# Paired scores on row halves, a mixer norm through token columns, a result turned by TensorE, six stream places

### What is the reference?

```python
def stick_breaking(q, k, v, sb_bias, q_pos, k_pos):
    z = jnp.einsum('bqhd,bkhd->bhqk', q, k) * (HEAD_DIM_SB ** -0.5) + sb_bias[None, :, None, None]
    mask = k_pos[None, :] < q_pos[:, None]
    log_1mb = jnp.where(mask, jax.nn.log_sigmoid(-z), 0.0)
    suffix = lax.cumsum(log_1mb, axis=3, reverse=True) - log_1mb
    a = jnp.where(mask, jnp.exp(jax.nn.log_sigmoid(z) + suffix), 0.0)
    return jnp.einsum('bhqk,bkhd->bqhd', a, v)

q, k, v, u, vm = split_projection(rmsnorm(h, norm_mix_g), w_in)      # u, vm through gelu
o_sb, o_mlp = stick_breaking(q, k, v, ...), u * (causal(w_s) @ vm + b_s)   # 8 heads x 64, 8 groups x 64
h = h + concat(rmsnorm(o_sb, gn_sb), rmsnorm(o_mlp, gn_mlp)) @ w_out
gate, up = split(rmsnorm(h, norm_ffn_g) @ w_up)                      # D_FF 2816
h = h + (gelu(conv3(gate)) * up) @ w_down
h = h + sigmoid(rmsnorm(h, norm_ple_g) @ w_ple_gate) * (p_i @ w_ple_proj)
y = rmsnorm(h, final_norm_g)
# SEQ 2048, D_MODEL 1024, 8 decode streams of 4 tokens over 2048 cached keys
```

### What was edited?

- The low part of q is kept once per head, on that head's 64 rows. Scores of both heads of a pair are made together every second unit: the low-q matmuls of the two heads have 64 rows each and lie on the two row halves of the array; the high-q matmuls stay at 128 rows. The product of the two low parts is no longer made.
- The q, u and vm weights stream through six places; loads of u and vm are issued ahead of the k and v stores.
- The decode rows of v and vm take two 512-column matmuls per block in place of three; low and high rows lie beside each other and are added later.
- The mixer's mean of squares is taken by one-column matmuls into token columns, its root by GpSimd, and a matmul turns it back into a row. In the norms behind, TensorE or GpSimd sums the squares where VectorE reduced them, and one-element activations bring ScalarE's tables beforehand.
- In the last tile of units ScalarE alone copies the turned weights. The first gate and up blocks go side by side over k.
- The result is turned by TensorE, scaled per token, and stored as tokens; the decode tokens likewise in a store of their own.

```diff
+    STREAM = (4, 5, 0, 1, 2, 3, 0, 1, 2, 3, 0, 1)
...
+                    earlier = [m for m in range(Q0, n) if slot_of(m) == slot_of(n)]
+                    if earlier:
+                        sp.wait_ge(*q_or_u_used(earlier[-1]))
...
+            def decode_rows(out, n, k):
+                hi, lo = rows_of(n, k % 2)
+                if k == 0:
+                    nc.tensor.matmul(out[0:32 + DEC, :], x_dec[:, k, :], hi, start=True, stop=False)
+                last = nc.tensor.matmul(out[0:DEC, :], x_dec[:, k, 0:DEC], lo, start=False, stop=False)
+                if k > 0:
+                    last = nc.tensor.matmul(out[0:32 + DEC, :], x_dec[:, k, :], hi, start=False, stop=k == KD - 1)
...
             def scores(n):
-                pe.wait_ge(*((vm_done, n + 1) if n < 2 else (z_out, n - 1)))
+                pe.wait_ge(*((vm_done, 2) if n == 0 else (z_out, n)))
...
                 for i in range(2):
-                    nc.tensor.matmul(out, q_hi[:, p, e, tokens], held, start=True, stop=False)
-                    last = nc.tensor.matmul(out, q_lo[:, p, e, tokens], held, start=False, stop=j > 0)
+                    for e in range(2):
+                        rows = slice(HD * e, HD * e + HD)
+                        nc.tensor.matmul(bank[e][:, columns], q_lo[rows, p, tokens], keys[j % 2][rows, p, e, :], start=True, stop=False, tile_position=(HD * e, 0))
+                    for e in range(2):
+                        last = nc.tensor.matmul(bank[e][:, columns], q_hi[:, p, e, tokens], keys[j % 2][:, p, e, :], start=False, stop=j > 0)
...
-            def om_mean():
-                nc.tensor.matmul(bank[7][:, 0:N], mean[:, :], rs[:, 0:N], start=True, stop=True).then_inc(bank7_ready, 1)
+            def om_means():
+                for a, b, col in ((OWN0, OWN0 + P, 0), (OWN0 + P, OWN0 + OWN, 1), (0, HALO, 2), (OWN0 + OWN, N, 3)):
+                    for k in range(PAIRS):
+                        last = nc.tensor.matmul(bank[7][0:b - a, col:col + 1], sq_mlp[:, k, a:b], mean[:, 0:1], start=k == 0, stop=k == PAIRS - 1)
...
+            for which, total, blocks in ((1, rs, KD), (2, y_sum, KD - 2)):
+                for mt in range(1, blocks):
+                    nc.gpsimd.tensor_tensor(total[:, :], sq[:, 0, :] if mt == 1 else total[:, :], sq[:, mt, :], ALU.add).then_inc(h_sum, 1)
...
-            sum_h(1)
             dve.wait_ge(rows_kept, JF)
             inverse(1)
...
-                if mt == 2:
-                    pe.wait_ge(h_sum, 2)
+                if mt == 0:
+                    pe.wait_ge(h_sum, KD - 1)
                     nc.tensor.matmul(bank[7][:, 0:N], mean[:, :], rs[:, 0:N], start=True, stop=True).then_inc(h_mean, 1)
...
-            for mt in range(KD):
-                pe.wait_ge(h_sq, 2 * KD + mt + 1)
-                last = nc.tensor.matmul(bank[7][:, 0:N], mean[:, :], sq[:, mt, :], start=mt == 0, stop=mt == KD - 1)
+            for part, squares in enumerate((y_sum, sq[:, KD - 2, :], sq[:, KD - 1, :])):
+                for g in range(2):
+                    last = nc.tensor.matmul(bank[Y_MEAN_BANK[g]][:, 0:1], squares[:, OWN0 + g * P:OWN0 + (g + 1) * P], mean[:, 0:1], start=part == 0, stop=part == 2)
...
+            for half in range(2):
+                act.wait_ge(y_turned, half + 1)
+                nc.scalar.activation(y_tok[:, 0, half * BANK:(half + 1) * BANK], bank[Y_BANK[0][half]], ACT.Copy, scale=y_root[:, 0:1]).then_inc(y_done_act, 1)
```

More of the change, by code:

```diff
@@ L243, in build_program @@
     w_landed = [sem(f"w_landed{n}") for n in range(8)]
-    s_landed = [sem(f"s_landed{n}") for n in range(4)]
+    s_landed = [sem(f"s_landed{n}") for n in range(6)]
     x_own_landed = [sem(f"x_own_landed{n}") for n in range(4)]
@@ L308, in at_slot, with slot_of, q_or_u_used @@
         return next((name for name, s in slots.items() if s == slot), None)
+    STREAM = (4, 5, 0, 1, 2, 3, 0, 1, 2, 3, 0, 1)
+    def slot_of(n):
+        return STREAM[n - Q0]
     def own_loads(n):
-        return sum(m % 4 == n % 4 for m in range(Q0, n + 1))
+        return sum(slot_of(m) == slot_of(n) for m in range(Q0, n + 1))
+    def q_or_u_used(n):
+        if n < U0:
+            return (q_used, n - Q0 + 1) if n < U0 - 1 else (q_ready, 4)
+        return (u_used, n - U0 + 1) if n < VM0 - 1 else ready("u3")
     def b_landed(n):
@@ L355, in build_program, with turned_out, root_made @@
     BIASED = (2, 5, 7, 10)
-    OUT_BANK = (5, 6, 0, 1, 2, 3, 4, 5)
-    PROJ_BANK = [7] + [(JF - 4 + mt) % 4 for mt in range(4)]
+    OUT_BANK = (5, 6, 0, 1, 2, 3, 4, 7)
+    MAIN, UP = (5, 6, 2, 3), (0, 1, 4)
+    PROJ_BANK = [7] + [MAIN[(JF - 4 + mt) % 4] for mt in range(4)]
     PROJ_BANK += PROJ_BANK[0:3]
+    Y_BANK = ((UP[0], UP[1]), (UP[2], 7))
+    Y_DEC_BANK, Y_MEAN_BANK = MAIN[0], (MAIN[2], MAIN[3], MAIN[1])
     def block_in(b):
         return max(mt for mt in range(KD) if OUT_BANK[mt] == b)
+    def turned_out(n):
+        last_tile = UNITS - HEADS
+        if n >= last_tile:
+            return turned_out_act, last_tile // 2 + n - last_tile + 1
+        return (turned_out_dve if n % 2 else turned_out_act), n // 2 + 1
+    OM_ROOT = 4
+    def root_made(t):
+        return t + 1 if t < OM_ROOT - 1 else t + 2
     def unit(n):
@@ L414, in _ @@
             sp.dma_start(x_land[1][:, :, 0:TILE], x_tiles[0]).then_inc(x_landed[1], 16)
-            load_w(U0)
             load_rows(3)
+            for c in range(2):
+                load_w(U0 + c)
             load_rows(4)
-            for c in range(1, 4):
+            for c in range(2, 4):
                 load_w(U0 + c)
+            for c in range(4):
+                load_w(VM0 + c)
+            load_rows(5)
             sp.wait_ge(k_out, 4)
@@ L424, in _ @@
             sp.dma_start(v_out_d, v[0][:, :, :]).then_inc(kv_stored, 16)
-            sp.wait_ge(v_dec_done, 1)
+            sp.wait_ge(dec_added, 1)
             sp.dma_start(v_dec_out, v_dec[:, :]).then_inc(kv_stored, 16)
[L427 to L430, removed]
+            sp.wait_ge(vm_used, 3)
             sp.dma_start(ws[:, :, :], w_spatial).then_inc(mixer_loaded, 16)
@@ L567, in _ @@
                     carry_in(n + 1)
+                if n % 8 in (4, 5) and n // 8 + 2 < TILES:
+                    root_of(n // 8 + 2, n % 8 - 4)
                 weigh(n)
+                if n == 7:
+                    om_root()
+                if n == BANK7["few_sum1"] + 2:
+                    pool.wait_ge(*left("few_sum1"))
+                    nc.gpsimd.tensor_tensor(dec_rows[0][:, :, :], dec_rows[0][:, :, :], dec_rows[1][:, :, :], ALU.add).then_inc(few_added, 1)
                 if n == 5:
@@ L583, in _ @@
                             load(page + k)
+            for p in (1, 2):
+                pool.wait_ge(mix_squared, p + 2)
+                if p == 2:
+                    pool.wait_ge(mix_added, 1)
+                nc.gpsimd.tensor_tensor(sq[:, PAIRS, :], sq[:, 0 if p == 1 else PAIRS, :], sq[:, p, :], ALU.add).then_inc(mix_added, 1)
             for mt in range(KD):
@@ L671, in _ @@
                             last.then_inc(v_ready, 1)
-                    last = split(bank[4][0:DEC, :], *x_of(0, k, DEC0, N), *rows_of(V0 + c, kk), k == 0, k == KD - 1)
+            pe.wait_ge(x_dec_made, 3)
+            for k in range(KD):
+                last = decode_rows(bank[4], V0 + k // 2, k)
             last.then_inc(v_dec_ready, 1)
@@ L881, in few_merge @@
             def few_merge():
-                pe.wait_ge(*left("few_sum1"))
+                pe.wait_ge(few_added, 1)
                 for p in range(PAIRS):
-                    for part in range(2):
-                        last = nc.tensor.matmul(bank[7][:, DEC * p:DEC * p + DEC], dec_rows[part][:, 2 * p:2 * p + 2, :].rearrange("q h d -> q (h d)"),
-                                                consts[:, C_MERGE:C_MERGE + DEC], start=part == 0, stop=part == 1)
+                    last = nc.tensor.matmul(bank[7][:, DEC * p:DEC * p + DEC], dec_rows[0][:, 2 * p:2 * p + 2, :].rearrange("q h d -> q (h d)"),
+                                            consts[:, C_MERGE:C_MERGE + DEC], start=True, stop=True)
                 last.then_inc(bank7_ready, 1)
@@ L985, in _ @@
                 if n == UNITS:
+                    turns(n - 2)
+                    sb_half(4, (0,))
                     sb_half(0, (0,))
@@ L988, in _ @@
                 if n == UNITS + 1:
-                    sb_half(0, (1,))
-                    sb_half(1, (1,))
-                    for mt in range(2, 5):
-                        sb_half(mt, (0, 1))
+                    turns(n - 2)
+                    sb_half(2, (0, 1))
+                    for mt in (4, 0, 1):
+                        sb_half(mt, (1,))
+                    sb_half(3, (0, 1))
                 if n >= 4 and n % 2 == 0:
@@ L997, in _ @@
                 sb_half(mt, (2,))
+            pe.wait_ge(*left("halo_merge"))
+            pe.wait_ge(mix_added, 2)
+            nc.tensor.matmul(bank[7][:, 0:N], mean[:, :], sq[:, PAIRS, :], start=True, stop=False)
```

(104 more changed lines are left out.)

360 lines of the change are left out of this document (206 added, 154 removed).

### What does the profiler show before the change?

How to read it: one execution, slowest core, us unless ns; L and a number is a source line. 1 busy time by engine, 2 the same in 40 slices (tenths; PEclk the granted TensorE clock), 3 DMA queues, 4 the chain that set the end, 5 groups by cost and what they waited for, 6 DMA issues and landing times.

```text
span 676.8 us, 14534 instructions; the slowest of 8 cores (670.2 to 676.8 us)
## 1 busy us (share of the span) xinstructions
PE 629.8 (93%) x4709; PEld 558.3 (82%) x4709; DVE 453.2 (67%) x707; ACT 359.8 (53%) x580; POOL 244.8 (36%) x401
## 2 busy tenths in 40 slices
PE   3999799989999989999999888799999999999983
PEld 3889579788787968878788777699999999999983
DVE  3557406858757676685847985599988888455564
ACT  4747335556464553646437652547655557434342
POOL 0101003536538467466724442415544443000001
PEclk9999799989999998999999999899999999999998
DMA  8929502041412515115133300646555655555301
GB/s 216 319 85 219 195 9 88 2 156 47 141 37 79 168 33 187 32 35 184 37 124 125 142 1 2 248 156 178 177 179 185 187 184 175 178 184 186 98 1 64
DMA packets 31168, 85.37 MB, mean 126 GB/s; under 512 B 3944, under 2 KB 12008, under 8 KB 30968
## 3 DMA queue, kind: packets, MB, share of 16 engines
q1 hardware_dynamic: 28536, 76.06, 35.8%
q0 software_dynamic: 2560, 8.39, 4.2%
HBM read 82.24 MB, written 2.20 MB: 125 GB/s over the span
## 4 chain that ended last, share of the span: by engine, by line
PE 78%; DVE 7%; issue 4%; DMA 4%; POOL 3%; ACT 2%; SPq 1%; DVEq 0%; ACTq 0%; POOLq 0%
PE bank L613 21%; PE bank L614 20%; PE bank L615 20%; PE bank L811 4%; PE bank L796 3%; PE bank L750 3%; PE bank L751 2%; DVE rest L1494 2%; DMA s_land<-weights 2%; DVE b_lo L1385 1%; DMA x_row<-x_rows 1%; DMA x_land<-x_own 1%; POOL pages L546 1%; POOL beta L542 1%; PE bank L640 1%
## 5 line engine op out<-in xcount | busy, mean ns | idle before, releaser
L1494 DVE TENSOR_TENSOR_SCAN rest<-rest 128x256 f32<-128x256 f32 x128 | 90.7, 749 | 49.8 <-ACT rest L1191 47.2
L613 PE MATMUL bank<-hn_hi,b_hi 128*128 128x264 f32 x416 | 120.6, 290 | 3.4 <-DVE hn_lo L1653 1.6
L542 POOL TENSOR_TENSOR beta<-beta,rest 128x512 f32<-128x512 f32 x64 | 75.2, 1175 | 130.4 <-DVE rest L1494 129.6
L615 PE MATMUL bank<-hn_hi,b_lo 128*128 128x264 f32 x416 | 119.1, 286 | 0.0
L614 PE MATMUL bank<-hn_lo,b_hi 128*128 128x264 f32 x416 | 119.0, 286 | 0.0
L1385 DVE TENSOR_TENSOR b_lo<-b_land,b_hi 128x1024 fp32r<-128x1024 f32 x84 | 102.8, 1243 | 13.6 <-ACT b_hi L1093 13.6
L1191 ACT ACTIVATE rest<-bank,minus_bias 128x512 f32<-128x512 f32 x64 | 44.0, 688 | 90.7 <-PE bank L751 74.2
L613 PE MATMUL bank<-x_hi,w_hi 128*128 128x256 f32 (+1 forms) x256 | 76.3, 298 | 11.8 <-DVE w_lo L1379 11.8
L1093 ACT ACTIVATE b_hi<-b_land 128x1024 fp32r<-128x1024 f32 x84 | 83.9, 1046 | 0.0
L613 PEld LDWEIGHTS bank<-hn_hi,b_hi 128*128 128x128 f32 x416 | 79.4, 191 | 5.2 <-issue 5.1
L614 PEld LDWEIGHTS bank<-hn_lo,b_hi 128*128 128x128 f32 x416 | 79.6, 191 | 0.1
(11 more groups left out here) (246 smaller groups left out, 1531.9 us busy)
## 6 DMA issues: line engine op xcount, KB each, us to landing
b_land<-weights SPq DMA_DIRECT2D x84, 512.0 KB, 4.6
x_row<-x_rows SPq DMA_DIRECT2D x16, 512.0 KB, 6.7
x_land<-x_tiles SPq DMA_DIRECT2D x7, 1024.0 KB, 5.7
s_land<-weights SPq DMA_DIRECT2D x12, 512.0 KB, 9.9
w_land<-weights SPq DMA_DIRECT2D x7, 512.0 KB, 10.9
x_land<-x_own SPq DMA_DIRECT2D x4, 264.0 KB, 8.8
x_res<-x_own SPq DMA_DIRECT2D x1, 1056.0 KB, 5.1
y_out<-y_sb SPq DMA_DIRECT2D x1, 528.0 KB, 2.7
```

The source lines that it names most:

```text
L542: nc.gpsimd.tensor_tensor(beta[n % 3][:, :, :], beta[n % 3][:, :, :], rest[n % 3][:, :, 1:TILE + 1], ALU.mult).then_inc(weighed, 1)
L613: nc.tensor.matmul(out, stat_hi, mov_hi, start=first, stop=False)
L615: return nc.tensor.matmul(out, stat_lo, mov_hi, start=False, stop=last)
L1494: nc.vector.tensor_tensor_scan(back, back, back, rest[n % 3][:, i, TILE:TILE + 1], ALU.mult, ALU.min).then_inc(scanned, 1)
```

### How fast was the old version?

| what | value |
|---|---|
| median of 3 runs | 678.65 us (677.59 to 678.76) |
| profiled execution, its own time | 678.34 us, span of its slowest core 676.8 us |
| spans of the 8 cores | 670.2 to 676.8 us |
| busy: TensorE, VectorE, ScalarE, GpSimd | 629.8, 453.2, 359.8, 244.8 us |
| TensorE busy, 13 to 60 us (k, v, q) | 47.0 of 47.0 us |
| 60 to 144 us (u, vm, first units) | 79.05 of 84.0 us, granted clock 0.96 |
| 144 to 210 us, 210 to 380 us (units) | 62.55 of 66.0, 166.53 of 170.0 us |
| 380 to 425 us (last units, output projection) | 38.19 of 45.0 us, clock 0.96 |
| 425 to 445 us (norm, first feed-forward blocks) | 16.16 of 20.0 us, clock 0.83 |
| 445 to 641 us (feed-forward) | all of it, clock 1.00 |
| 641 to 655, 655 to 676.8 us (gate, last norm) | 11.95 of 14.0, 11.15 of 21.8 us |
| decode rows of v, vm: record of one 512-column matmul | 393 to 422 ns, 48 of them |

### What was expected?

TensorE was taken to bound the kernel, busy 629.8 of 676.8 us. Savings of 6 + 3.5 - 1.5 + 6 + 5 + 6.5 = 25.5 us, taken as 24 us, gave 654.5 us, range 646 to 665 us.

### Faster or slower?

New time over old: 0.9667, so faster.

The changed kernel takes 655.89 us (median of four; 655.43 us the fastest), against 678.45 us before (the median above, with one more execution): ratio 0.9667 with a 95% interval of 0.9648 to 0.9686. The forecast was 654.5 us, so the total came out close. Its parts did not, as the experiments show.

A forecast was written before the change was run, and what follows sets the result against it.

The forecast's parts named there:

- took 1.5 us off the sum: Whole kernel: something lost where VectorE or ScalarE become the limit in the first stage, so 25.5 us was taken as 24.
- if the row halves run side by side, two slots of 0.12 us go per pair: Low-q score matmuls: two 0.12 us slots saved per pair, 7.5 us over 32 pairs, taken as 6 us for slack.
- The streamed weights: TensorE's wait for the streamed u weights, 5.0 us, was to go with two more places.
- The start: Start of the kernel: about 1 us of waits was to go.
- The decode rows: Decode rows: 16 matmuls of 512 columns go, at about 0.22 us each, saving 3.5 us.
- The mixer norm: Mixer's one-column matmuls add 3.5 us, less about 2 us of a square root wait that goes: 1.5 us lost.
- The last units and the output norm: At 380 to 445 us, TensorE idles about 10.6 us; ScalarE copies, loaded tables and side by side blocks return 5 us.
- The end: Tail: reduction and its TensorE wait leave the path, final norm steps shrink, new turns and store cost about 1: 6.5 us saved.
- The forecast of the slow side: Paired scores needing both banks empty stall TensorE 1.4 us in each of 32 pairs: about 704 us; chance of slower 0.04.

### Why the prediction came out close, and which steps were wrong

**The main cause of the gain** is that TensorE no longer waits in the middle of the program, and that its clock falls less often. As a mean of the eight cores, TensorE's waits behind its first matmul fell from 24.8 to 3.3 us, and what the half clock added while it worked from 6.9 to 0.9 us. Two runs show parts of it. Putting only the k and v stores back ahead of the vm weight loads cost 7.6 us (663.45 against 655.89 us): 4.9 us more of waits and 3.0 us more of half clock. Putting only two orders of the attention units back (GpSimd's roots of the input norm behind its product, and half of the last tile's copies on VectorE) cost 9.6 us (665.53 us): 5.4 us more of waits, nearly all for those roots, and 3.9 us more of half clock. These runs bring back 10.3 of the 21.5 us of waits; most of the others stood in the last units and the output norm, and no run takes them apart. The two ends gave 6.7 us more. TensorE's own work, with waits and half clock taken out, did not fall; it rose by 13.0 us, from 620.0 to 633.0 us.

**The close total is luck.** The forecast booked 6 us less work of TensorE, 14.6 us of waits and start, and 4.9 us behind the last gate matmul, and took 1.5 us off the sum. Measured as a mean of the eight cores it was 13.0 us more work, 30.1 us of waits, start and clock, and 4.1 us behind TensorE's last matmul. So two misses, of 19 us and of 15.5 us, nearly made up for each other.

**The wrong step: "if the row halves run side by side, two slots of 0.12 us go per pair ... I take 6 us."** The halves do run side by side, and the change still loses. A pair of heads takes 1.40 us, where two single heads took 1.15 us before. With the low-q matmuls over all 128 rows again, and the paired order kept, a pair followed by the same matmul takes 0.95 us and the kernel 641.49 us: the row halves cost 14.4 us, more than the whole growth of TensorE's work (it falls to 618.1 us). The price is in changing between halves and whole array: a whole-array matmul starts 0.31 us behind the halves and not 0.12 us. With the same eight matmuls ordered so that two of the four changes go, a pair takes 1.10 us and the kernel 644.55 us. The Trainium skill, in "TensorEngine Tiling (Array Packing)", section Tiling Modes, says that changing the tiling mode, and not just the tile, drains TensorE. By that rule, the trace agrees: each change stretches the distances around it, though two row-half matmuls start 3 to 4 ns apart. With whole-array matmuls and both heads' scores made at one place, the scores took 33.6 us of TensorE on core 0, where the kernel before took 41.9 us. That part of the change looks good; it was not put in alone.

**The missing step: the clock.** The sum counted each wait once and nothing behind it. As a mean of the eight cores 6.0 us came back from the clock, on core 0 about 11 us. Part of the waits was missing as well: 3.8 us of waits for GpSimd's roots of the input norm were in no term, and the last units gave about twice what was booked. Against that the scores of all heads take 46.6 us of TensorE on core 0 and 41.9 us before: 4.7 us more and not 6 us less, and this leaves out the stretched distance ahead of each pair. The Trainium skill says in "TensorE: Matmul & The Clock Gate", Part 1, that the slow clock is the default state and that activity releases it. By that rule, the trace agrees: with the k and v stores ahead of the vm loads there was a wait of 5.2 us and the clock stood at 0.86 over a 24 us stretch, and with the wait gone it stood at 1.00. What a wait costs in clock is uneven, though. In the kernel before, every core waited 2.2 us near 250 us; on cores 0, 3 and 6 the clock was 0.50 for the next 3.4 us, and on the other five it stayed at 1.00.

**The streamed weights: right size, wrong cause.** I booked 5.0 us of waits for the u weights, to go with two more places for streamed weights. With four places again the kernel takes 656.77 us, 0.9 us more. What took the wait away was the order of the queue: with the stores of k and v ahead of the vm loads it takes 663.45 us, even with six places. The longest wait of that kind in the trace before, 4.1 us of 5.0 us, was for the first vm weight and not for u; its load was issued at 59.8 us, behind four stores, and took 10.55 us to land. In the changed kernel the last of the vm loads was issued by 63.4 us, with the stores behind it. Four places with the old order were not run on the changed kernel.

**The start** was booked with 1 us. The first matmul starts at 8.0 us and not at 11.8 us on core 0 (7.9 and 10.5 us as a mean of the eight cores), though about 1.6 us of waits in that stage came new.

**The decode rows** were booked with 3.5 us and are worth 2.5 us: with three matmuls again the kernel takes 658.39 us. Their 16 matmuls cost 3.9 us of TensorE's work, but waits and the end were 1.3 us shorter with them.

**The mixer norm** was booked at 1.5 us lost. Its one-column matmuls take 2.15 us and the turn back 1.18 us in the changed trace, about as forecast, and the 2.1 us wait for ScalarE's root is gone. But right behind the one-column matmuls (within 0.6 us of their end) the clock falls on three of the eight cores of the changed kernel, the slowest among them, though TensorE has no wait there. The slowest core, in a window over the one-column matmuls and one over the stretch behind them (start:end, length, busy time of PE, PEld, DVE, ACT, POOL, granted clock, DMA share, GB/s):

```profile
121.77:124.09 2.32, 2.32 (x36) 2.28 (x36) 1.21 (x1) 0.23 (x1) 1.43 (x4) 1.00 0.00 0
124.60:128.01 3.41, 3.41 (x12) 2.11 (x9) 2.15 (x4) 0.00 (x0) 0.00 (x0) 0.50 0.02 5
```

That is 1.7 us. The kernel before has no such stretch near there on any core, and each of the six variants that were run, all with the same one-column matmuls, has one within 1.4 us of their end on two to six cores. The norm was not run alone, so its net and the cause of that fall stay open.

**The last units and the output norm** were booked with 5 us, which was about half of what they gave. On core 0 the stretch from the last tile's first score to the first feed-forward matmul took 54.7 us before and 43.7 us after: 9.2 us of the 11.0 us are waits that went, and 1.7 us is a stretch at half clock. How the gain splits among the preloaded tables, ScalarE's copies and the side by side blocks was not isolated. With VectorE's copies put back together with the old order of the roots, TensorE waited 1.0 us for a copy where it waits 0.9 us in the changed kernel, so the copies alone did not make the waits of before.

**The end** was booked with 6.5 us, 1.6 us of it ahead of the last gate matmul. From the start of that matmul to the end it was 14.6 us before and 12.2 us after on core 0. The time to the last computed value shrank by 4.0 us, from 11.3 to 7.3 us, where 4.9 us was booked, but the last stores end 4.9 us behind the last computed value and not 3.3 us.

**The forecast of the slow side** was that paired scores stall TensorE for two sigmoids. No wait of TensorE for ScalarE's sigmoids appears on any core of the changed kernel or of the six variants that were run.

### What carries over to other kernels?

Price a row- or column-tiled matmul with the changes of tiling around it: if whole-array matmuls stand on both sides, packing two of them saves one slot and can cost several, so group the tiled ones or leave them whole. When TensorE is busy nearly all of the span, as here with 93%, list all its waits first and keep a term for the clock that falls behind them: here 6.9 us beside 24.8 us of waits as a mean of the cores, and from 1.9 to 12.3 us on single cores. Look at more than one core for that. And look at what stands ahead of a load in its queue before adding buffers.

### What did the runs show of the hardware that I had not expected?

- A change between row halves and the whole array: the next matmul starts 0.31 us behind two 256-column row-half matmuls, against 0.12 us among whole-array matmuls. Four changes per pair of heads cost 0.45 us inside the pair (1.40 against 0.95 us) and about 0.1 us ahead of it, two cost 0.15 us. Over the program TensorE's work is 633.0 us with four changes a pair, 621.9 us with two and 618.1 us with none (means of the eight cores).
- Waits bring lost clock, unevenly. 5.4 us more of waits came with 3.9 us more of half clock, 4.9 us with 3.0 us (means of the eight cores); a wait of 2.2 us that all eight cores had was followed by a clock of 0.50 on three of them.
- The clock also fell without a wait: on the slowest core to 0.50 for 3.4 us, half a microsecond behind 32 one-column matmuls, though TensorE had not waited there.
- The program ended 4.7 us after the issue of its last store at 646.2 us on core 0, though that store is only 128 rows by 1 KB; two stores of 512 KB stood just ahead of it.
